# A hybrid attention and mixture-of-experts layer: VectorE's attention steps in another order, and the output summed in a scratch tensor

## What was changed

Five things are changed. (1) VectorE's top-k rounds: they stood one at a time in the index scores of tiles 2 and 3 (16 of them), then two in a step or one, by the step's number; now five stand after each of the projection steps 9 and 10, and then two in every step until they are used up. (2) VectorE's order in a step: the head sums and the rounds come after the differential and sparse outputs instead of before them, and diff_a is that of the unit before (`unit(n - 1, "diff")`), behind the maximum of this step's unit. (3) DIAG, eight 128x128 multiples of the identity, is made by VectorE ahead of the attention loop and not by GpSimd, and lies in another buffer. (4) The sums of the experts go to a DRAM scratch tensor with 128 rows more than needed, so that rows without a token are added there, with nothing out of bounds; all four start tiles are stored by SyncE, and GpSimd fills the additional rows. (5) After the last scatter SyncE copies the scratch tensor to the output, 2 MB in four DMAs.

```diff
--- before.py
+++ after.py
@@ -99,7 +99,7 @@
 
         xhat_dram = nc.dram_tensor("xhat_scratch", (Q * T, DQ), F32, kind="Internal").ap()
 
-        acc_dram = out.rearrange("t (h d) -> (t h) d", h=Q)
+        acc_dram = nc.dram_tensor("acc_scratch", (Q * T + P, DQ), F32, kind="Internal").ap()
 
 
         W = sb("W", 6 * 8192)
@@ -167,7 +167,7 @@
         x2 = W[:, 16384:20480].rearrange("p (t d) -> p t d", t=NT)
         XH2 = W[:, 20480:24576].rearrange("p (t d) -> p t d", t=NT)
         h2T = W[:, 0:4096].rearrange("p (k t) -> p k t", k=KT)
-        DIAG = X[:, 1024:2048].rearrange("p (k n) -> p k n", k=KT)
+        DIAG = W[:, 0:1024].rearrange("p (k n) -> p k n", k=KT)
         G1B = W[:, 4096:5120]
         SOUT = W[:, 5120:7168].rearrange("p (t d) -> p t d", t=NT)
         WTMP = W[:, 7168:7680]
@@ -354,12 +354,12 @@
             sp.wait_ge(sem("router_done"), 1)
             whole("down", 0, DOWN, 0)
 
-            for t in range(1, NT):
+            for t in range(NT):
                 sp.wait_ge(sem("start_ready"), t + 1)
                 sp.dma_start(acc_dram[Q * t * P:Q * (t + 1) * P, :].rearrange("(p h) d -> p (h d)", h=Q),
                              x2[:, t, :]).then_inc(sem("start_stored"), 16)
             sp.wait_ge(sem("xhat_stored"), 16 * NT)
-            sp.wait_ge(sem("start_stored"), 16 * (NT - 1))
+            sp.wait_ge(sem("start_stored"), 16 * NT)
             sp.wait_ge(sem("scattered"), 16)
             whole("gate", 1, GATE, 1)
             sp.wait_ge(sem("stab_ready"), 1)
@@ -387,6 +387,11 @@
             total = sp.snap(blocks_before(NE))
             sp.wait_ge(sem("scattered"), total * 16 + 16)
             settle(sp, "sp")
+            for q in range(4):
+                sp.dma_start(out[q * P:(q + 1) * P, :],
+                             acc_dram[Q * q * P:Q * (q + 1) * P, :].rearrange("(t h) d -> t (h d)", h=Q)) \
+                    .then_inc(sem("out_stored"), 16)
+            sp.wait_ge(sem("out_stored"), 64)
 
 
         @block.gpsimd
@@ -412,11 +417,8 @@
                            router_w.rearrange("(q p two) e -> p q two e", p=P, two=2)).then_inc(sem("small_loaded"), 16)
 
 
-            pool.wait_ge(sem("mod_read"), 3)
-            pool.wait_ge(sem("rows_loaded"), 16 * 9)
-            for k in range(KT):
-                ins = pool.tensor_tensor(DIAG[:, k, :], ident, mod[:, 16 + k:17 + k].to_broadcast([P, P]), ALU.mult)
-            ins.then_inc(sem("diag_ready"), 1)
+            pool.wait_ge(sem("xhat2_ready"), 1)
+            pool.dma_start(acc_dram[Q * T:Q * T + P, :], x2[:, 0, 0:DQ]).then_inc(sem("scattered"), 16)
 
             pool.wait_ge(sem("g2b_ready"), 2)
             pool.wait_ge(sem("brow_loaded"), 48)
@@ -454,9 +456,6 @@
             pool.wait_ge(sem("gidx_ready"), 1)
             gather()
 
-            pool.wait_ge(sem("start_ready"), 1)
-            pool.dma_start(acc_dram[0:Q * P, :].rearrange("(p h) d -> p (h d)", h=Q), x2[:, 0, :]) \
-                .then_inc(sem("scattered"), 16)
             pool.sem_inc(sem("ysb_ready"), 1)
             for n in (1, 2):
                 pool.wait_ge(sem("gathered"), 16 * n)
@@ -467,7 +466,7 @@
                 pool.tensor_copy(gidx[:, 0:1], tabi[:, n:n + 1]).then_inc(sem("gidx_ready"), 1)
                 pool.wait_ge(sem("gidx_ready"), n + 1)
                 gather()
-            pool.wait_ge(sem("start_stored"), 16 * (NT - 1))
+            pool.wait_ge(sem("start_stored"), 16 * NT)
             pool.wait_ge(sem("stab_ready"), 1)
             with pool.Fori(0, total) as b:
                 b1 = pool.snap(b + 1)
@@ -491,7 +490,7 @@
                 pool.wait_ge(sem("ysb_ready"), b + 2)
                 settle(pool, "pool")
                 pool.indirect_dma_start(out=acc_dram, out_offset=bass.IndirectOffsetOnAxis(ap=gidx[:, 1:2], axis=0),
-                                        in_=ysb, in_offset=None, bounds_check=Q * T - 1, oob_is_err=False,
+                                        in_=ysb, in_offset=None, bounds_check=Q * T + P - 1, oob_is_err=True,
                                         compute_op=ALU.add).then_inc(sem("scattered"), 16)
             pool.wait_ge(sem("gathered"), total * 16 + 48)
 
@@ -1176,14 +1175,6 @@
                 own(tt(heads[:, :, 8:16], ta[:, :, 8:16], tb[:, :, 0:8], ALU.add), "heads_ready", n + 1)
 
 
-            def topk_round(i, r):
-
-                link(dve.max(sm[:, 96:104], AM[i]))
-                link(dve.match_replace(AM[i], sm[:, 96:104], AM[i], TAKEN))
-                if r == 15:
-                    link(ts(AM[i], AM[i], TAKEN, NEG, ALU.not_equal, ALU.mult))
-
-            rounds = [(i, r) for i in range(1, NT) for r in range(16)]
             def index_scores(m):
 
                 i, h = units_c[m]
@@ -1195,11 +1186,17 @@
                 else:
                     ins = stt(AM[i], REL[:, m % 2, 0:nk], w, AM[i], ALU.mult, ALU.add)
                 own(ins, "rel_used", m + 1)
-                if i >= 2:
-                    topk_round(*rounds.pop(0))
                 if h == 7:
                     link(dve.memset(AM[i][0:64, nk - 64:nk], NEG))
 
+            def topk_round(i, r):
+
+                link(dve.max(sm[:, 96:104], AM[i]))
+                link(dve.match_replace(AM[i], sm[:, 96:104], AM[i], TAKEN))
+                if r == 15:
+                    link(ts(AM[i], AM[i], TAKEN, NEG, ALU.not_equal, ALU.mult))
+
+            rounds = [(i, r) for i in range(1, NT) for r in range(16)]
             dve.wait_ge(sem("rows_loaded"), 16 * 9)
 
             link(dve.memset(AM[0], 0.0))
@@ -1251,8 +1248,14 @@
                 head_sums(n)
                 head_scale(n)
                 head_turn(n)
+                if n >= 9:
+                    for _ in range(5):
+                        topk_round(*rounds.pop(0))
                 if n in ADA_AFTER:
                     mod_evac(ADA_AFTER[n])
+            for k in range(KT):
+                ins = ts(DIAG[:, k, :], ident, mod[:, 16 + k:17 + k], None, ALU.mult)
+            ins.then_inc(sem("diag_ready"), 1)
             stt(amp[:, 8:16], mod[:, 32:40], 1.0, cols[:, 16:24], ALU.add, ALU.mult).then_inc(sem("amp2_ready"), 1)
 
             for n in range(NSTEP):
@@ -1276,12 +1279,7 @@
                     link(dve.tensor_reduce(sm[:, 32:34], pair[:, :, 0:nk], AX, ALU.max))
                     own(ts(sm[:, 36 + 2 * (m % 2):38 + 2 * (m % 2)], sm[:, 32:34], -SCALE, None, ALU.mult),
                         "diff_max", m + 1)
-                if S0 < s_ and s_ - 1 < NTR:
-                    (head_sums, head_scale, head_turn)[p_](s_ - 1)
-                for _ in range(2 if n < 3 or p_ == 0 else 1):
-                    if rounds:
-                        topk_round(*rounds.pop(0))
-                if d := unit(n, "diff"):
+                if d := unit(n - 1, "diff"):
                     i, h, m = d
                     nk = (i + 1) * P
                     s0 = 40 + 2 * (m % 4)
@@ -1306,6 +1304,11 @@
                     dve.wait_ge(sem("sparse_out_done"), m + 1)
                     own(ts(SOUT[:, i, h * HD:(h + 1) * HD], bank[(5, 7)[(n - 1) % 2]][:, P:P + HD],
                            sm[:, 60 + m % 4:61 + m % 4], None, ALU.mult), "sparse_out", m + 1)
+                if S0 < s_ and s_ - 1 < NTR:
+                    (head_sums, head_scale, head_turn)[p_](s_ - 1)
+                for _ in range(2):
+                    if rounds:
+                        topk_round(*rounds.pop(0))
                 if sub_norm(n) is not None:
 
                     i = sub_norm(n)
@@ -1451,6 +1454,7 @@
                 own(tt(RH[:, js, 0:MAXB], RAW[:, js], ge[:, js].unsqueeze(2).to_broadcast(g3(MAXB)), ALU.mult),
                     "onehot_ready", hf + 1)
 
+            dve.wait_ge(sem("scattered"), 16)
 
             def add_bias(n):
 
```

## The computation

```python
mod = silu(c) @ w_ada + b_ada                    # six vectors: sh1, sc1, g1, sh2, sc2, g2
h = rms_norm(x, norm1_g) * (1 + sc1) + sh1
proj = h @ w_in
# differential attention, 4 heads, chunk-causal
a = softmax(q1 k1^T) - lam * softmax(q2 k2^T);  a_out = rms_norm(a @ v) * 0.8
# sparse attention, 8 heads: indexer scores, 128 best keys of each query
score = sum_h relu(iq_h ik^T) * iw_h;  idx = top_k(score, 128)
b_out = softmax(q k[idx]^T) @ lat[idx] @ w_uv
x = x + g1 * (concat(a_out, b_out) @ w_out)
h2 = rms_norm(x, norm2_g) * (1 + sc2) + sh2
# top 4 of 32 experts, clamped SwiGLU, weights of each 3 x 4 MB
x = x + g2 * moe(h2)
```

## The kernel as it stood

| | |
|---|---|
| time, median of 3 | 1559.16 us |
| profiled execution: its time, its span | 1559.16 us, 1557.2 us |
| granted TensorE clock, mean | 0.959 |
| busy: PE, DVE, ACT, POOL | 1413.7, 589.3, 251.1, 326.6 us |
| 180 to 215 us (sparse units): PE, DVE busy | 32.53, 32.37 us of 35 |
| 250 to 290 us (last sparse units): PE, DVE | 40.00, 16.77 us of 40 |
| 290 to 400 us (differential units): PE, DVE | 92.68, 61.53 us of 110 |
| 460 to 1500 us (experts): PE busy, DMA share, GB/s | 979.41 us of 1040, 0.96, 384 |
| last scatter-add of GpSimd: start, length | 1551.17 us, 1.59 us |

### Profiler output for the unedited kernel

One profiled execution on the slowest core, in us unless ns is written; L12 is line 12 of the kernel. 1 busy time (PEld: TensorE's weight loads), 2 busy tenths in 40 slices (PEclk: granted clock), 3 DMA queues, 4 the chain that ended last, 5 costly groups with the idle time before them and its releaser, 6 DMA issues.

```text
span 1557.2 us, 53881 instructions
## 1 busy us (share of the span) xinstructions
PE 1413.7 (91%) x22298; PEld 897.4 (58%) x22299; DVE 589.3 (38%) x1770; ACT 251.1 (16%) x730; POOL 326.6 (21%) x518
## 2 busy tenths in 40 slices
PE   4988999978968879999999999999999999998896
PEld 2554556644445546666666666666666666664553
DVE  1158896455473223333333333333333333322232
ACT  2133345432101001010101011111111111110000
POOL 1200000000022213232323232222322222221222
PEclk8999999988968989999999999999999999998998
DMA  9962110010358997979797999999999999999993
GB/s 367 316 241 109 55 55 1 1 67 15 132 230 314 413 418 277 414 270 413 274 406 275 411 396 413 400 405 409 398 410 413 413 416 413 413 413 415 416 411 125
DMA packets 88330, 473.09 MB, mean 304 GB/s; under 512 B 12324, under 2 KB 21768, under 8 KB 39144
## 3 DMA queue, kind: packets, MB, share of 16 engines
q1 hardware_dynamic: 72208, 451.86, 70.8%
q0 software_dynamic: 15664, 20.36, 5.8%
q10 hardware_dynamic: 424, 0.43, 0.1%
HBM read 460.02 MB, written 14.42 MB: 305 GB/s over the span
## 4 chain that ended last, share of the span: by engine, by line
PE 56%; DMA 17%; DVE 17%; ACT 4%; issue 3%; SPq 3%; DVEq 0%; POOL 0%; POOLq 0%; ACTq 0%
PE psum L1094 16%; PE psum L1072 14%; DMA W<-w_down 13%; PE psum L1054 7%; PE psum L796 6%; PE psum L860 3%; DMA W<-w_up 2%; SPq L335 2%; PE psum L1080 2%; DVE SMALL L1510 2%; DVE SMALL L1505 2%; DMA W<-w_in 2%; ACT SMALL L715 2%; DVE W L1182 1%; DVE SMALL L1508 1%
## 5 line engine op out<-in xcount | busy, mean ns | idle before, releaser
L1054 PE MATMUL psum<-W,SMALL 128*32 128x128 f32 x9984 | 338.2, 280 | 11.1 <-DMA W<-w_up 11.1
L1094 PE MATMUL psum<-W,SMALL 128*32 128x256 f32 x4992 | 312.5, 390 | 22.3 <-DMA W<-w_down 16.3
L1072 PE MATMUL psum<-W,SMALL 128*32 128x256 f32 x4992 | 287.4, 382 | 27.2 <-issue 25.2
L1054 PEld LDWEIGHTS psum<-W,SMALL 128*32 128x32 f32 x9984 | 279.6, 109 | 46.6 <-DMA W<-w_up 13.9
L1072 PEld LDWEIGHTS psum<-W,SMALL 128*32 128x32 f32 x4992 | 161.5, 111 | 145.1 <-issue 43.7
L1094 PEld LDWEIGHTS psum<-W,SMALL 128*32 128x32 f32 x4992 | 147.0, 111 | 136.3 <-DMA W<-w_down 23.4
L1505 DVE TENSOR_TENSOR SMALL<-psum,biasT 128x256 f32<-128x256 f32 x78 | 33.1, 425 | 455.1 <-PE psum L1080 455.1
L796 PE MATMUL psum<-W 128*128 128x512 f32 (+1 forms) x384 | 167.8, 571 | 2.6 <-DMA W<-w_in 2.6
L493 POOL DMA_INDIRECT out<-SMALL,gidx x78 | 124.5, 1596 | 75.2 <-POOL SMALL L490 68.0
L711 ACT ACTIVATE SMALL<-psum 128x256 f32<-128x256 f32 x78 | 30.0, 384 | 669.1 <-PE psum L1072 669.1
L478 POOL COPY SMALL<-SMALL 128x256 f32<-128x256 f32 x78 | 31.2, 400 | 442.4 <-PE psum L1028 442.4
(11 more groups left out here) (258 smaller groups left out, 1240.7 us busy)
## 6 DMA issues: line engine op xcount, KB each, us to landing
W<-w_up SPq DMA_DIRECT2D x128, 1024.0 KB, 27.4
W<-w_gate SPq DMA_DIRECT2D x128, 1024.0 KB, 20.9
W<-w_down SPq DMA_DIRECT2D x128, 1024.0 KB, 29.2
W<-w_ada SPq DMA_DIRECT2D x12, 2048.0 KB, 13.9
W<-w_in SPq DMA_DIRECT2D x5, 2048.0 KB, 7.6
W<-w_out SPq DMA_DIRECT2D x1, 4096.0 KB, 13.2
W<-x SPq DMA_DIRECT2D x4, 512.0 KB, 15.7
W<-x SPq DMA_DIRECT2D x1, 2048.0 KB, 7.8
```

The source lines that it names most:

```text
L1054: ins = pe.matmul(bank[2 + hf][BS * q:BS * q + BS, 0:P], xT[:, k % 2, k // 2, :], w, start=(k == 0), stop=(k == KT - 1))
L1072: ins = pe.matmul(bank[0][BS * q:BS * q + BS, 0:DQ], xT[:, k % 2, k // 2, :], GATE[s][:, k, DQ * q:DQ * q + DQ], start=(k == 0), stop=(k = ...
L1094: ins = pe.matmul(bank[6][BS * q:BS * q + BS, 0:DQ], aT[:, 4 * hf + i, :], DOWN[s][:, k, DQ * q:DQ * q + DQ], start=(k == 0), stop=(k == K ...
```

## On the chip

Slower: a run takes 3.6% more time than it did.

The changed kernel takes 1615.74 us (median of four, 1613.61 to 1617.51); the kernel before took 1558.51 us in the same comparison. The ratio is 1.0358, with a 95% interval of 1.0328 to 1.0389: slower by 57 us, where 37 had been forecast. The time lies just above the forecast range, which ended at 1614.

What follows compares the result with a forecast made beforehand. The change adds work to three places that already set the pace: sparse attention (VectorE and TensorE balanced), differential attention, and experts and end. 1559 + 9 + 12 + 7 + 9 = 1596 us, range 1574 to 1614.

Steps and rivals of the forecast that it cites:

- Differential steps: Differential attention: transposes wait for next maximum and combination, about 2.5 us in some eight steps, 20 us; 8 back; +12 us.
- Start of the sparse loop: Ahead of the attention loop: the six rounds saved are about spent on DIAG, for which TensorE now waits; 0 us.
- Sparse steps: Sparse attention: six rounds per three steps, done by step 18, give VectorE about 11 us more until then; +9 us.
- Expert loop and end: Expert loop: 1,792 padding rows really added, +7 us; end: 2 MB output copy after the last scatter, +9 us.
- The way to a kernel that isn't slower: Differential steps: combination hides behind exponential, sixteen steps 1.2 us shorter (-19), about 1549 us; faster 0.03, same 0.03.

## Looking back

### Why the forecast had the direction right and the size too small

**The main cause** is the late P1 combination in the differential steps. The combination (P1 minus the scaled P2, on VectorE) is what TensorE's transposes need, and it now stands behind the next unit's maximum. Done alone on the old kernel it cost 30 us of time (1588.4 against 1558.9 us) and 25.7 us in the differential stretch, from the first differential scores to the router (174.9 against 149.2), against 25.0 in that stretch with the whole change. Next come DIAG (eight multiples of the identity, now made by VectorE and not by GpSimd) behind VectorE's top-k rounds, 11.5 us (with DIAG alone made earlier, the changed kernel went from 1615.7 to 1604.3 us), scratch tensor and copy, 11.0 us (left alone with the new order in a step, 1569.9 us), and the new schedule of the rounds, 8.6 us (alone, 1567.5 us). Their sum, 61 us, is near the 57 measured.

**Differential steps: mechanism right, size half.** The forecast said that TensorE's transposes would wait behind the next unit's maximum and the combination, 2.5 us in eight steps, 20 us, and that 8 us would come back because VectorE needn't wait for the exponential: +12. That net term is the forecast's largest miss, 12 against 25, and all its parts were mis-sized. The waits of TensorE for the combination were eleven and summed to 35.5 us, not 20: most were 2.5 to 3.3 us, near the 2.5 that had been forecast, but where VectorE also had a tile's norm and residual to do before the next maximum, they reached 5.5 us, since the transposes now hang behind all of that as well. The clock stood in the forecast at nothing: with the gaps the granted clock was 0.88 instead of 0.91, and the same matmuls took 131.0 us of busy time instead of 123.2, 7.8 us more. And more came back than the 8 us forecast: TensorE's idle time outside the new waits fell from 26.0 us to 8.4, by 17.6, of which 10.3 had been waits for the exponential ahead of the next scores. Together, 35.5 + 7.8 - 17.6 = 25.7 us, with the late combination alone. Whether those waits went because the combination came later, or because TensorE itself came later and found its inputs ready, no run tells apart. The gaps weren't filled with other work: the next pieces of the output projection stand behind the transposes in TensorE's list. The Trainium skill ("PSUM — Partial Sum Buffer", Engine vs sequencer instructions) says that matmuls start in program order and that VectorE's queue is first in, first out; the trace agrees, where in one step the transposes started 2.7 us late, at 355.56 us, and the next pieces of the output projection 0.9 us behind them.

**Start of the sparse loop: missed.** The forecast set DIAG's cost against the six top-k rounds saved there and took zero; the loop started 9.0 us later, 1.3 of them chance ahead of the first index scores. The forecast counted operations, and DIAG's eight take only 1.66 us. What cost was their place in the order. TensorE had finished its projections at 146.1 us and needed DIAG for its next matmuls; VectorE made it last, at 155.95, behind the last index scores, a head's norm and turn, and five rounds of 0.98 us. TensorE waited 11.6 us, ran at half clock afterwards (0.50 granted), and VectorE, the engine that sets the pace of the sparse steps, then idled 5.9 us for it. With the same eight operations on the same engine placed ahead of the last index scores and the rounds all of that went: the first sparse maximum came 7.8 us earlier (chance taken off), the first eight sparse steps took 30.5 us instead of 35.0, and the kernel 11.5 us less. The saved rounds were worth something, too: with the new schedule of the rounds alone and DIAG left on GpSimd TensorE's first scores came 6.7 us earlier than before, 5.0 of them gained behind the first index scores.

**Sparse steps: mechanism right, and most of the excess was DIAG's.** The forecast was +9 us, from 11 us of rounds that fall into steps where VectorE is full, 2 of which come back; the stretch from the first sparse to the first differential scores grew by 13.4, and as much when it is counted from VectorE's first sparse maximum. Of these, 4.5 us went when DIAG alone was made earlier (1.4 of them may be chance), and the other 8.9 are the forecast's 9. With the new schedule alone the stretch grew by 15.3 us, but 4.9 of these are first scores that lay ready while VectorE finished its last rounds, which leaves 10.4. What drawing rounds forward costs shows by itself: eight 512-wide rounds drawn forward, with no work added, put 12.1 us more of VectorE's work into the first 16 steps, made them 13.7 us longer and returned 1.2 in the next eight. In the kernel before both engines were nearly full in those first 16 steps (VectorE 56.9 and TensorE 60.5 of 63.0 us busy), so VectorE's longer list became the time of a step, and in the last steps TensorE sets the pace anyway (33.53 of 33.53 us busy).

**Expert loop and end: right in direction, each somewhat too large.** The forecast was +7 us for rows without a token, which are now added to the scratch tensor, and +9 for the copy at the end; measured were +4.1 and +6.9. Of the 4.1, 3.2 us went when the padding rows were skipped again. The price of a row had been taken from the queue's packets, 5.8 ns each, 10 us for 1,792 rows; but skipping the rows left the packets at 15,568 and only took 1.83 MB away, 1,792 rows of 1 KB. Here a skipped row was thus not a saved packet, and the price of 5.8 ns wasn't that of a row. The copy of 2 MB from DRAM to DRAM took 9.1 us from its first issue to the end, about as forecast, but the kernel before also needed 6.0 us from the start of its last scatter to its end, and 2.1 us of the copy fall into that time.

**The way to a kernel that isn't slower** was that the late combination hides behind the exponential and shortens the differential steps, by 19 us in all. VectorE's wait for the exponential ahead of the combination did go, 20.8 us before, and TensorE's other waits shrank by 17.6; but TensorE, busier than VectorE in this stretch (123.2 against 79.7 of 149.2 us), got 35.5 us of new waits and 7.8 of slower clock for it. Where the last 0.9 us of the expert loop's 4.1 come from (the scratch tensor's place, or chance) stays open, as do the 3.4 us by which the four parts exceed the whole.

### What to carry to other kernels

Ask of each operation that moves to another engine or another step who waits for its result and what stands ahead of it there; eight operations of 1.7 us in all cost 11.5 us because they stood last in the list. Before deferring a result by one step, look at where its consumer stands in its own order; here the engine with time to spare was relieved (VectorE, busy 79.7 of 149.2 us), and the busier one (TensorE, 123.2) was made to wait with its next work behind the wait. And look at how full both engines are in a stretch before drawing work forward into it: here 12.1 us drawn forward into steps in which both were over 90% busy cost 12.6, although the total stayed the same.

### What the hardware showed

Rows out of bounds in an indirect scatter-add were skipped in bytes and not in packets: 15,568 packets with 21.79 MB when they were added, 15,568 with 19.96 MB when they were skipped. Their cost in a loop whose DMA engines were 96 to 97% busy was 3.2 us for 1,792 rows, in one profiled execution each.

A pause of 11.6 us of TensorE cost more than its length: the next 16 matmuls took 3.79 us at a granted clock of 0.50 instead of 1.95, and the clock was still 0.69 on average over the ten microseconds from 160 us.
